# A two-layer diffusion step with expert layers: the sample tiles of layer 1 prepared in two halves instead of one pass

## The edit

The mixer of layer 1 for the sample tiles, the scores and the routing ran once over four tiles. Now they run in two passes. The first takes in tiles 1, 2 and 3 (projections, norms), gives attention, pooling, output projection, scores and routing for tiles 1 and 2. The second takes in tile 4 and gives the same for tiles 3 and 4, with the projections of tiles 2 and 3 kept from the first. The weights `odd_w_in`, `odd_w_out` and `peer_w_q` of layer 1 are loaded in each pass. The wait for the fourth summed tile of layer 0 stands before the routing of each pass (for the first pass it stood before the projection of tile 4). The copy of the gate of layer 1's expert part, which all sample tiles share, is put behind that wait. Buffers in the arena are laid out anew. `experts` now takes a piece of the chain behind every 4 rows in every tile that has pieces; before it was 8 rows in the sample tiles, and in tile 0 of layer 0 a pace of 1, 4 or 2 for u and 2 for v.

```diff
-        def modulate(l, which, tiles, norm, part=None):
-
-
-            part = part or tiles
-            first = part[0] == tiles[0]
+        def modulate(l, which, tiles, norm, keep_gate=True):
+
+
+            part = tiles
...
-                if not first:
-                    return
...
-                if first:
-                    dve.wait_ge(*mods_in)
-                    nc.vector.scalar_tensor_tensor(mod[:, 1], mod[:, 1], 1.0, norm_row, ALU.add, ALU.mult).then_inc(*dve_did.up())
-                if which:
+                dve.wait_ge(*mods_in)
+                nc.vector.scalar_tensor_tensor(mod[:, 1], mod[:, 1], 1.0, norm_row, ALU.add, ALU.mult).then_inc(*dve_did.up())
+                if which and keep_gate:
                     nc.vector.tensor_copy(gates[:, c], mod[:, 2]).then_inc(*dve_did.up())
...
-        def mixer1(tiles, parts):
-            T = len(tiles) * P
-            n_t = len(tiles)
-            prompt = tiles == PROMPT
-            hT_ready = yield from modulate(1, 0, tiles, I["norm_mix"], parts[0])
-            zo = view("Z", 0, n_t * ODD_IN).rearrange("p (t n) -> p t n", t=n_t)
+        def mixer1(own, new, seen):
+
+            T = len(own) * P
+            n_t = len(own)
+            prompt = own == PROMPT
+            last_t = seen[-1]
+            hT_ready = yield from modulate(1, 0, new, I["norm_mix"])
+
+            def zo(t):
+                return view("Z", ODD_IN * max(t - 1, 0), ODD_IN)
             pool_m = view("TMP", 0, 3072).rearrange("p (m w s) -> p m w s", m=6, w=4)
             plT = view("TMP", 3072, 512)
             gain_q, gain_k = view("TMP", 4352, 64), view("TMP", 4416, 64)
-            pw_sb = aux(tiles, 2304, 512).rearrange("p (w d) -> p w d", w=4)
+            pw_sb = view("Z", 5120, 512).rearrange("p (w d) -> p w d", w=4)
...
             rows_in = ld.now()
-            z_all, qk_ready = [], []
             pace[0] = 4
-            for part in parts:
-                if part != parts[0]:
-
-                    while tiles_summed[0] < len(SAMPLE):
-                        yield
-                    hT_ready = yield from modulate(1, 0, tiles, I["norm_mix"], part)
-                places = [t - tiles[0] for t in part]
-                for col0, n in ((0, 512), (512, 256), (768, 512)):
-                    yield from project(I["odd_w_in"][0], col0, n, places, lambda t, col0=col0, n=n: zo[:, t, col0:col0 + n], hT_ready)
-                z_ready = last_emptied(state["items"] - 1)
-                z_all += z_ready
-                meet("v")
-                qk_ready = yield from qk_norm_rope(lambda n: zo[:, places[n], :], part, [(8, gain_q), (2, gain_k)], aux(tiles, 0, 640), z_ready + [rows_in])
+            for col0, n in ((0, 512), (512, 256), (768, 512)):
+                yield from project(I["odd_w_in"][0], col0, n, range(len(new)), lambda b, col0=col0, n=n: zo(new[b])[:, col0:col0 + n], hT_ready)
+            z_ready = last_emptied(state["items"] - 1)
+            meet("v")
+            qk_ready = yield from qk_norm_rope(lambda b: zo(new[b]), new, [(8, gain_q), (2, gain_k)], view("Z", 7168, 640), z_ready + [rows_in])
...
-                        for m in z_all + [rows_in]:
+                        for m in z_ready + [rows_in]:
                             pe.wait_ge(*m)
                     open_bank(pe, i)
-                    for t in range(n_t):
-                        srcs = [(t, 0 if prompt else 1 if t == 0 else 3 if t == n_t - 1 else 2)]
-                        if t:
+                    for b, t in enumerate(own):
+                        srcs = [(t, 0 if prompt else 1 if t == SAMPLE[0] else 3 if t == SAMPLE[-1] else 2)]
+                        if not prompt and t > SAMPLE[0]:
                             srcs.append((t - 1, 4))
-                        if t < n_t - 1:
+                        if not prompt and t < SAMPLE[-1]:
...
+            n_k = len(seen) + 1
             kdup = view("TMP", 1024, n_k * 256).rearrange("p (t n r d) -> p t n r d", t=n_k, n=2, r=2)
...
-            qT = (view("Z", 5120, 2048) if not prompt else view("Z", 2048, 512)).rearrange("p (b t) -> p b t", b=4)
-            yield from transposes([[zo[:, t, b * P:(b + 1) * P] for b in range(4)] for t in range(n_t)],
+            qT = view("Z", 7168, 4 * T).rearrange("p (b t) -> p b t", b=4)
+            yield from transposes([[zo(t)[:, b * P:(b + 1) * P] for b in range(4)] for t in own],
                                   lambda t: qT[:, :, t * P:(t + 1) * P], qk_ready)
 
-            kT = aux(tiles, 0, 2 * n_k * P).rearrange("p (n t) -> p n t", n=2)
+            kT = view("Z", 6144, 2 * n_k * P).rearrange("p (n t) -> p n t", n=2)
...
-            oc = aux(tiles, 1536, 512)
+            oc = view("Z", 5632, 512)
...
+                lo, hi = max(t - 1, seen[0]), min(t + 1, last_t)
                 nkb = hi - lo + 2
-                masks = ([1] if t else []) + ([nkb - 1] if t < n_t - 1 else [])
-                return ([(0, n_t * P, P), (P, lo * P, (nkb - 1) * P)], nkb, masks,
-                        [vc1] + [zo[:, b, 640:768] for b in range(lo, hi + 1)])
+                masks = ([1] if t > SAMPLE[0] else []) + ([nkb - 1] if t < SAMPLE[-1] else [])
+                return ([(0, len(seen) * P, P), (P, (lo - seen[0]) * P, (nkb - 1) * P)], nkb, masks,
+                        [vc1] + [zo(b)[:, 640:768] for b in range(lo, hi + 1)])
...
-            yield from attention([(t, pair) for t in range(n_t) for pair in range(4)], scores, weights, values, keep)
+            yield from attention([(t, pair) for t in own for pair in range(4)], scores, weights, values, keep)
             meet()
-            yield from out_project(I["odd_w_out"][0], tiles, lambda k: ocT[:, k, :] if k < 4 else odT[:, k - 4, :], [])
+            yield from out_project(I["odd_w_out"][0], own, lambda k: ocT[:, k, :] if k < 4 else odT[:, k - 4, :], [])
...
+        def score_block(n_t, n, blk):
+
+            if n_t != 2:
+                return view("Z", n * 2048 + blk * 512, 512)
+            if n == 0:
+                return view("Z", 5120 + blk * 512, 512)
+            return view("MOD", 512 + blk * 512, 512) if blk < 3 else view("Z", 7168, 512)
+
+        def score_list(n_t, n, b):
+            return score_block(n_t, n, b // 4)[:, b % 4 * P:(b % 4 + 1) * P]
+
         def route_scores(l, tiles, ready):
 
             T, n_t = len(tiles) * P, len(tiles)
-            s_all = view("Z", 0, n_t * 2048).rearrange("p (t n) -> p t n", t=n_t)
...
-        def prepare_experts(l, tiles):
-            ready = yield from modulate(l, 1, tiles, I["norm_ffn"])
+        def prepare_experts(l, tiles, keep_gate=True):
+            ready = yield from modulate(l, 1, tiles, I["norm_ffn"], keep_gate)
             yield from route_scores(l, tiles, ready)
...
             while tiles_summed[0] < len(SAMPLE) - 1:
                 yield
-            yield from mixer1(SAMPLE, [SAMPLE[:-1], SAMPLE[-1:]])
-            yield from prepare_experts(1, SAMPLE)
-            for n, t in enumerate(SAMPLE):
-                yield from route(1, t, n, 4)
+            for own, new, seen in (([1, 2], [1, 2, 3], [1, 2, 3]), ([3, 4], [4], [2, 3, 4])):
+                yield from mixer1(own, new, seen)
+                yield from prepare_experts(1, own, keep_gate=False)
+                while tiles_summed[0] < len(SAMPLE):
+                    yield
+                if own[0] == SAMPLE[0]:
+                    @block.vector
+                    def _(dve):
+                        link(dve, dve_did, nc.vector.tensor_copy(gates[:, 1], mod[:, 2]))
+                for n, t in enumerate(own):
+                    yield from route(1, t, n, 2)
 
         def prompt1():
-            yield from mixer1(PROMPT, [PROMPT])
+            yield from mixer1(PROMPT, PROMPT, PROMPT)
...
         while (0, SAMPLE[0]) not in routed:
             next(beside)
         for t in SAMPLE:
-            experts(0, t, beside, lambda: 8, lambda: 8)
-        experts(0, 0, beside, lambda: pace[0], lambda: 2)
+            experts(0, t, beside, lambda: 4, lambda: 4)
+        experts(0, 0, beside, lambda: 4, lambda: 4)
         for t in SAMPLE:
-            experts(1, t, beside, lambda: 8, lambda: 8)
+            experts(1, t, beside, lambda: 4, lambda: 4)
```

More of the change, by code:

```diff
@@ L1395, in _ @@
                     sp.wait_ge(*qk_ready[0])
-                    sp.dma_start(O["new_win_k"].rearrange("b e t h d -> (b e t) (h d)"), zo[:, 0, 512:640]).then_inc(*st.up())
-                    sp.dma_start(O["new_win_v"].rearrange("b e t h d -> (b e t) (h d)"), zo[:, 0, 640:768]).then_inc(*st.up())
-            n_k = n_t + 1
+                    sp.dma_start(O["new_win_k"].rearrange("b e t h d -> (b e t) (h d)"), zo(0)[:, 512:640]).then_inc(*st.up())
+                    sp.dma_start(O["new_win_v"].rearrange("b e t h d -> (b e t) (h d)"), zo(0)[:, 640:768]).then_inc(*st.up())
+            n_k = len(seen) + 1
             kdup = view("TMP", 1024, n_k * 256).rearrange("p (t n r d) -> p t n r d", t=n_k, n=2, r=2)
```

(34 more changed lines are left out.)

3 lines of the change are left out of this document (1 added, 2 removed).

## What the kernel has to compute

```python
def sink_attention(q, k_ctx, v_ctx, sink, k_lat=None, v_lat=None):
    scale = WIN_DH ** -0.5
    l = q.shape[1]
    n_ctx = k_ctx.shape[1]
    local = k_lat is not None
    span = Q_BLOCK + 2 * WINDOW
    if local:
        pad = ((0, 0), (WINDOW, WINDOW), (0, 0), (0, 0))
        kp = jnp.pad(k_lat, pad)
        vp = jnp.pad(v_lat, pad)

    def block(qb, j):
        s = [jnp.einsum('bqngd,bknd->bngqk', qb, k_ctx, preferred_element_type=F32) * scale]
        if local:
            start = j * Q_BLOCK
            kl = lax.dynamic_slice_in_dim(kp, start, span, axis=1)
            vl = lax.dynamic_slice_in_dim(vp, start, span, axis=1)
            qpos = start + jnp.arange(Q_BLOCK)
            kpos = start - WINDOW + jnp.arange(span)
            ok = (jnp.abs(qpos[:, None] - kpos[None, :]) <= WINDOW) & (kpos >= 0)[None, :] & (kpos < l)[None, :]
            sl = jnp.einsum('bqngd,bknd->bngqk', qb, kl, preferred_element_type=F32) * scale
            s.append(jnp.where(ok, sl, NEG_INF))
        sk = jnp.broadcast_to(sink.astype(F32)[None, :, :, None, None], s[0].shape[:-1] + (1,))
        p = jax.nn.softmax(jnp.concatenate(s + [sk], axis=-1), axis=-1).astype(v_ctx.dtype)
        o = jnp.einsum('bngqk,bknd->bqngd', p[..., :n_ctx], v_ctx)
        if local:
            o = o + jnp.einsum('bngqk,bknd->bqngd', p[..., n_ctx:n_ctx + span], vl)
        return o

    return sweep_blocks(block, q)

def pool_mixer(u, w, scale):
    bn, l, _ = u.shape
    uf = u.astype(F32)
    cs = jnp.pad(jnp.cumsum(uf, axis=1), ((0, 0), (1, 0), (0, 0)))
    t = jnp.arange(l)
    parts = []
    for gi, wl in enumerate(POOL_WINDOWS):
        lo = jnp.clip(t - wl // 2, 0, l)
        hi = jnp.clip(t + wl - wl // 2, 0, l)
        csg = cs[:, :, gi * POOL_GROUP:(gi + 1) * POOL_GROUP]
        mean = (csg[:, hi] - csg[:, lo]) / (hi - lo).astype(F32)[None, :, None]
        parts.append(mean - uf[:, :, gi * POOL_GROUP:(gi + 1) * POOL_GROUP])
    pooled = jnp.stack(parts, axis=2)
    y = jnp.einsum('blgc,gcd->blgd', pooled, w.astype(F32)).reshape(bn, l, MIX_HALF) * scale.astype(F32)
    return y.astype(u.dtype)

def peer(h, w_q, sub_keys, u_tab, v_tab):
    bn, l, d = h.shape
    t = bn * l
    x = h.reshape(t, d)
    q = (x @ w_q).reshape(t, PEER_HEADS, 2, PEER_DK_HALF)
    s = jnp.einsum('thcd,hckd->thck', q, sub_keys, preferred_element_type=F32)
    s1, i1 = lax.top_k(s[:, :, 0], PEER_TOPK)
    s2, i2 = lax.top_k(s[:, :, 1], PEER_TOPK)
    cand = (s1[..., :, None] + s2[..., None, :]).reshape(t, PEER_HEADS, PEER_TOPK * PEER_TOPK)
    cidx = (i1[..., :, None] * PEER_NKEYS + i2[..., None, :]).reshape(t, PEER_HEADS, PEER_TOPK * PEER_TOPK)
    best, pos = lax.top_k(cand, PEER_TOPK)
    idx = jnp.take_along_axis(cidx, pos, axis=-1)
    gate = jax.nn.softmax(best, axis=-1)
    nc = t // PEER_CHUNK

    def chunk(args):
        xc, ic, gc = args
        a = jax.nn.gelu(jnp.einsum('td,thkd->thk', xc, jnp.take(u_tab, ic, axis=0), preferred_element_type=F32))
        return jnp.einsum('thk,thkd->td', (gc * a).astype(v_tab.dtype), jnp.take(v_tab, ic, axis=0))

    out = lax.map(chunk, (x.reshape(nc, PEER_CHUNK, d),
                          idx.reshape(nc, PEER_CHUNK, PEER_HEADS, PEER_TOPK),
                          gate.reshape(nc, PEER_CHUNK, PEER_HEADS, PEER_TOPK)))
    return out.reshape(bn, l, d).astype(h.dtype)

def odd_mixer(h, i, P, rope, cache):
    bn, l, _ = h.shape
    z = h @ P['odd_w_in'][i]
    nq = WIN_HEADS * WIN_DH
    nkv = WIN_KV_HEADS * WIN_DH
    q, k, v, u = jnp.split(z, [nq, nq + nkv, nq + 2 * nkv], axis=-1)
    q = rms_norm(q.reshape(bn, l, WIN_KV_HEADS, WIN_GROUP, WIN_DH), P['win_q_norm'][i])
    k = rms_norm(k.reshape(bn, l, WIN_KV_HEADS, WIN_DH), P['win_k_norm'][i])
    v = v.reshape(bn, l, WIN_KV_HEADS, WIN_DH)
    sink = P['win_sink'][i].reshape(WIN_KV_HEADS, WIN_GROUP)
    if cache is None:
        o_c = sink_attention(q, k, v, sink)
    else:
        cos, sin = rope['win']
        o_c = sink_attention(apply_axial_rope(q, cos, sin), cache['win_k'][:, i].astype(k.dtype),
                             cache['win_v'][:, i].astype(v.dtype), sink, apply_axial_rope(k, cos, sin), v)
    o_d = pool_mixer(u, P['pool_w'][i], P['pool_scale'][i])
    out = jnp.concatenate([o_c.reshape(bn, l, MIX_HALF).astype(o_d.dtype), o_d], axis=-1) @ P['odd_w_out'][i]
    state = (k, v) if cache is None else None
    return out, state

def trunk_layer(x, l, mod, P, rope, cache):
    shift_m, scale_m, gate_m, shift_f, scale_f, gate_f = jnp.split(mod, 6, axis=-1)
    h = rms_norm(x, P['norm_mix'][l]) * (1.0 + scale_m) + shift_m
    if l % 2 == 0:
        o, st = even_mixer(h, l // 2, 0.8 - 0.6 * math.exp(-0.3 * l), P, rope, cache)
    else:
        o, st = odd_mixer(h, l // 2, P, rope, cache)
    x = x + gate_m * o
    h = rms_norm(x, P['norm_ffn'][l]) * (1.0 + scale_f) + shift_f
    x = x + gate_f * peer(h, P['peer_w_q'][l], P['peer_sub_keys'][l], P['peer_u'][l], P['peer_v'][l])
    return x, st
```

## The kernel as it stood

| what | value |
| --- | --- |
| median of 3 runs | 5650.41 us |
| lowest to highest | 5639.48 to 5655.66 us |
| the profiled execution's own time | 5645.68 us |
| its span in the trace | 5643.9 us |
| VectorE busy | 3470.1 us (61%) |
| TensorE matmul busy | 2742.9 us (49%) |
| GpSimd busy (issue of gathers) | 2578.6 us (46%) |
| moved by the gather queue | 1342.34 MB in 368640 packets |
| moved by the queue of the plain DMAs | 199.50 MB |

### Its profile

How to read it: one execution, slowest core, us unless ns; L and a number is a source line. 1 busy time by engine, 2 the same in 40 slices (tenths; PEclk the granted TensorE clock), 3 DMA queues, 4 the chain that set the end, 5 groups by cost and what they waited for, 6 DMA issues and landing times.

```text
span 5643.9 us, 31416 instructions
## 1 busy us (share of the span) xinstructions
PE 2742.9 (49%) x7999; PEld 1250.4 (22%) x7999; DVE 3470.1 (61%) x6785; ACT 665.1 (12%) x1658; POOL 2578.6 (46%) x2564
## 2 busy tenths in 40 slices
PE   7756567305408615516564387901611833705327
PEld 1433333101102212203312243400200312301102
DVE  6031532598894576594624763199797577696784
ACT  1111221001001101101101131100100200101001
POOL 0000000156756647665322462045754765767776
PEclk9668558758859858858887698955965966958769
DMA  5231002288988999999586794168998999999999
GB/s 199 104 76 55 2 30 82 101 316 321 338 305 327 369 322 378 388 376 349 200 312 225 269 326 158 52 251 287 352 331 304 365 394 386 367 358 394 411 391 369
DMA packets 462313, 1543.67 MB, mean 274 GB/s; under 512 B 48604, under 2 KB 62044, under 8 KB 457772
## 3 DMA queue, kind: packets, MB, share of 16 engines
q0 software_dynamic: 368640, 1342.34, 63.1%
q1 hardware_dynamic: 93512, 199.50, 10.2%
HBM read 1529.38 MB, written 12.29 MB: 273 GB/s over the span
## 4 chain that ended last, share of the span: by engine, by line
DVE 28%; PE 25%; DMA 21%; POOL 15%; issue 8%; ACT 2%; SPq 1%; DVEq 1%; POOLq 0%; ACTq 0%
POOL arena L1764 15%; DVE arena L1807 14%; DMA arena<-in_peer_v_dram,arena 6%; DMA arena<-in_peer_u_dram,arena 6%; PE ps L1612 4%; PE ps L662 3%; PE ps L1884 3%; DMA arena<-in_ada_w_dram 3%; PE ps L772 2%; PE ps L1885 2%; PE ps L314 2%; PE ps L811 2%; DMA arena<-in_odd_w_in_dram 2%; PE ps L1185 1%; DVE arena L1563 1%
## 5 line engine op out<-in xcount | busy, mean ns | idle before, releaser
L1764 POOL DMA_INDIRECT arena<-in_peer_u_dram,arena x1280 | 1223.1, 956 | 2435.9 <-DVE arena L1730 1446.9
L1764 POOL DMA_INDIRECT arena<-in_peer_v_dram,arena x1280 | 1355.3, 1059 | 615.3 <-issue 321.7
L1807 DVE CUSTOM_DVE_ANT_0 arena<-arena,ps 128x1024 f32<-128x1024 f32 x1280 | 1503.2, 1218 | 205.6 <-DMA arena<-in_peer_u_dram,arena 114.2
L1896 DVE SCALAR_TENSOR_TENSOR arena<-arena 128x1024 f32<-128x1024 f32 x640 | 822.1, 1285 | 705.9 <-DMA arena<-in_peer_v_dram,arena 669.4
L1884 PE MATMUL ps<-arena 128*128 128x512 f32 x1280 | 726.0, 650 | 381.2 <-DMA arena<-in_peer_v_dram,arena 344.2
L1885 PE MATMUL ps<-arena 128*128 128x512 f32 x1280 | 670.6, 606 | 0.0
L1907 PE MATMUL ps<-arena 128*128 128x512 bf16 x20 | 9.0, 549 | 995.1 <-DVE arena L1807 995.1
L1877 ACT ACTIVATE arena<-arena 128x128 f32<-128x128 f32 x640 | 252.8, 401 | 1155.1 <-PE ps L1885 1153.8
L1884 PEld LDWEIGHTS ps<-arena 128*128 128x128 f32 x1280 | 203.3, 193 | 802.9 <-DMA arena<-in_peer_v_dram,arena 543.9
L1612 PE MATMUL ps<-arena 128*128 128x512 f32 (+1 forms) x1024 | 292.3, 447 | 67.9 <-DMA arena<-in_peer_w_q_dram 67.9
L1885 PEld LDWEIGHTS ps<-arena 128*128 128x128 f32 x1280 | 249.6, 195 | 318.8 <-issue 318.8
(11 more groups left out here) (231 smaller groups left out, 2717.0 us busy)
## 6 DMA issues: line engine op xcount, KB each, us to landing
arena<-in_ada_w_dram SPq DMA_DIRECT2D x24, 2048.0 KB, 9.1
arena<-in_peer_w_q_dram SPq DMA_DIRECT2D x16, 2048.0 KB, 15.4
arena<-in_peer_u_dram,arena POOLq DMA_INDIRECT x1280, 6.8
arena<-in_peer_v_dram,arena POOLq DMA_INDIRECT x1280, 6.4
arena<-in_even_w_in_dram SPq DMA_DIRECT2D x8, 2048.0 KB, 16.8
arena<-mod_rows SPq DMA_DIRECT2D x8, 1536.0 KB, 6.8
arena<-in_odd_w_in_dram SPq DMA_DIRECT2D x6, 2048.0 KB, 17.2
arena<-s_in SPq DMA_DIRECT2D x4, 2048.0 KB, 12.2
```

What stands on the lines that cost most here:

```text
L1764: nc.gpsimd.indirect_dma_start(out=ring[:, j, :], out_offset=None, in_=table, in_offset=bass.IndirectOffsetOnAxis(ap=expert[:, t, n:n + 1] ...
L1807: nc.vector.tensor_tensor_reduce(ring[:, j, :], ring[:, j, :], h_banks, 1.0, 0.0, ALU.mult, ALU.add, kept).then_inc(u_used, 1)
L1896: nc.vector.scalar_tensor_tensor(acc, ring[:, j, :], wslot[:, parity, j:j + 1], acc, ALU.mult, ALU.add).then_inc(acc_used, 1)
```

## On the chip

The edit hardly moved the run time (-0.4%).

The kernel took 5620.17 us (median of 7 runs, 5607.19 to 5629.48) against 5639.48 us for the kernel before on the same chip (5633.0 to 5655.66). The ratio is 0.996, with a 95% interval of 0.9943 to 0.9978: faster by 0.4%, clear of the noise but far under the forecast gain. The forecast was 5350 us, with a range of 5220 to 5480. That is 38.5 us apart where the medians are 19 us apart, mostly because the traced execution after the change was the fastest of its seven.

What follows compares the result with a forecast made beforehand. It took how fast gathered rows come and go as the bound, interrupted by two holes. 5650 - 359 (holes) - 100 (stalls) + 140 (shared engines) + 40 (reloading) = 5371, taken as 5350 us, range 5220 to 5480.

Steps and rivals of the forecast that it cites:

- The two holes in the gathers: Gathers stop 76 us for the prompt's layer 0 routing and 283 us for layer 1's tile 1; both go, 359 us.
- the prompt tile of layer 0: This tile took 625 us, 165 us of it stalls; some 100 us go as heavy work is spread over more tiles.
- what is given back: Work of the 283 us hole now shares engines with gathers: 140 us charged, plus 40 us for reloading weights.
- the larger hole: The 283 us before layer 1's tile 1 is routed; TensorE busy 194 us, VectorE 87 us; half of 281 us charged.
- 40 us for reloading weights: Loading the weights again, about 15 MB, adds 40 us.
- 21 us more off: The terms summed to 5371 us, but the forecast took 5350 us.
- four v rows on TensorE: Four of each eight v rows cost TensorE about 2.5 us each, so its work beside v rows costs nearly its length.
- VectorE work beside u rows: A u row costs VectorE 1.22 us against 1.36 us of DMA, so VectorE work there costs nearly its length.
- The way to the other side: Pieces wait on weights or another engine, the ring drains, nine tiles lose 45 us each: 5690 us; slower had chance 0.06.

## Review

### Why most of the forecast gain did not come

**The main cause.** The two holes in the gathers, 359 us together, did close. The work that had filled them, and more of the other work in the early tiles, then stood beside gathers, and the gathers lost 321 us there: the stretches in which v rows are gathered grew by 290 us, those of u rows by 31 us. GpSimd's waits for free ring slots show the same, 323 us more. What is left is 38 us between first and last gather, and 0.4% in the measured time. Each part of the change was also run by itself. A piece of the other work behind every 4 gathered rows, with the undivided pass, lengthened the v stretches by 110 us; the two passes at the old paces (8 rows in the sample tiles) did so by 175 us. Each alone made the kernel slower (5746.3 and 5677.1 us against 5641.53), since 303 and 251 us of holes were left; only together do they close them. Where the extra time lies by tile differs, so the two numbers are no split of the 290 us.

**What held: the holes.** The forecast took 359 us off, and the trace shows 358.8 us.

**What held: the prompt tile of layer 0.** It was to lose about 100 us of stalls, as heavy work was spread over more tiles, and lost 117 us (606 to 489). It has 65 pieces of the chain beside it, where it had 107. The gain was paid for elsewhere: the four tiles ahead of it took over that work.

**The step that failed: what is given back.** The forecast charged half of the work seen in the larger hole, 140 us, plus 40 us for reloading weights. Against these 180 us the tiles other than layer 0's prompt tile gave back 438 us: 383 us in the four sample tiles of layer 0 and 55 us in layer 1. The sum so comes to -359 - 117 + 438 = -38 us, where the forecast had -279 us and then took 21 us more off without a reason. The forecast counted engine time in the larger hole alone, and missed two things. First, it saw that the early tiles draw twice the pieces, but charged nothing for that: each sample tile of layer 0 now draws 65 pieces, before 33 (50 in the last, with those that were due before its hole ended). In the third tile 32 of the 65 are empty, because the chain waits there for that tile's own sum, so half of the pieces of that tile do nothing. In all, 419 pieces that hold work lie beside gathers, before 340 (and 61 in the holes). The number is not all: with the undivided pass and a piece behind every 4 rows it was 348, and the stretches still grew by 144 us. Second, a piece holds its engines in their order, and its waits count as well as its work. The 40 us for reloading can't be told apart from this in any run; the queue of plain DMAs did move 219.36 MB instead of 199.50, 20 MB more where 15 were forecast.

**Which engine was priced wrongly.** The forecast took four v rows on TensorE as 10 of the 10.9 us that DMA needs for eight rows, so that further TensorE work there would cost nearly its length. In the v stretch without pieces TensorE is busy 126 of 172 us, 7.9 us for eight rows. With 138.5 us of matmuls that add zeros put beside v rows, the stretches grew by 25 us, 18% of it and little more than they differ by from run to run; with 268.9 us of reductions on VectorE whose result is not used they grew by 147 us, 55% of it. The other half of the step, that VectorE work beside u rows costs nearly its length, was not tested by itself.

**The way to the other side that the forecast named.** Each piece would wait for weights or for another engine, and nine tiles would lose 45 us each, in total 5690 us. That is 70 us above the measured time, the forecast 270 us below it. Its size came nearer, its distribution did not hold: seven tiles have pieces, and the four sample tiles of layer 0 lost 96 us each. Its mechanism is a part of what happened, as the waits below show.

**How a denser pace costs, in rows.** The timeline of VectorE in the first tile's v stretch, kernel after (start us, us, engine, line, operation, [idle before it]); only the v rows (L1895) are shown, and between them lies one piece of routing:

```profile
1422.52 2.67 DVE L1895 SCALAR_TENSOR_TENSOR arena<-arena 128x1024 f32<-128x1024 f32 x2 [0.33 <-DVE arena L1557]
...
1430.51 2.67 DVE L1895 SCALAR_TENSOR_TENSOR arena<-arena 128x1024 f32<-128x1024 f32 x2 [0.30 <-DVE arena L1557]
...
1438.52 2.68 DVE L1895 SCALAR_TENSOR_TENSOR arena<-arena 128x1024 f32<-128x1024 f32 x2 [0.33 <-DVE arena L1557]
```

From one start to the next are 8.0 us for 4 gathered rows, 2.67 us for its two v rows and 5.3 us for the piece. VectorE doesn't wait for a row here. Eight rows so take 16.0 us, while a tile without pieces needs 172 us for 128 rows, 10.8 us for eight. The kernel before in the same stretch:

```profile
1348.52 1.28 DVE L1896 SCALAR_TENSOR_TENSOR arena<-arena 128x1024 f32<-128x1024 f32 x1 [0.33 <-DVE arena L1566]
1351.36 1.28 DVE L1896 SCALAR_TENSOR_TENSOR arena<-arena 128x1024 f32<-128x1024 f32 x1 [1.55 <-DMA arena<-in_peer_v_dram,arena]
1354.11 1.28 DVE L1896 SCALAR_TENSOR_TENSOR arena<-arena 128x1024 f32<-128x1024 f32 x1 [1.47 <-DMA arena<-in_peer_v_dram,arena]
1356.63 1.28 DVE L1896 SCALAR_TENSOR_TENSOR arena<-arena 128x1024 f32<-128x1024 f32 x1 [1.24 <-DMA arena<-in_peer_v_dram,arena]
...
1361.13 1.28 DVE L1896 SCALAR_TENSOR_TENSOR arena<-arena 128x1024 f32<-128x1024 f32 x1 [0.33 <-DVE arena L1566]
```

One piece for eight rows (another part of the routing, 3.2 us long): 12.6 us from start to start, and VectorE has time to wait for three rows. At the 10.8 us of a tile without pieces its four rows of 1.28 us leave it 5.7 us, so by VectorE's time alone one piece of 5.3 us would fit into a round of eight rows and a second wouldn't. That is an estimate: the round shown with one shorter piece took 12.6 us, not 10.8, so even one piece has a price. By the same count TensorE has less time left, 2.9 us of 10.8, and it is the added work above that singles out VectorE, not the busy shares. Moving one v row of eight from TensorE to VectorE, which the forecast's own reasoning about TensorE would have called a relief, made the kernel 76 us slower. The granted clock fell there too, from 0.743 to 0.717, so not all of the 76 us need be VectorE's. With a piece behind every 8 v rows, every 4 u rows, the v stretches fell by 251 us and the u stretches rose by 236 us; as pieces had also moved from v to u rows, this doesn't show that wide spacing pays.

**How a piece's waits cost, in rows.** The longest wait of GpSimd in the v stretches, on its timeline, and what TensorE did meanwhile:

```profile
2469.97 1.32 POOL L1763 DMA_INDIRECT arena<-in_peer_v_dram,arena  x1 [49.15 <-PE ps L1884]
```

```profile
2412.44 9.90 PE L314 MATMUL ps<-arena 128*2 128x512 f32 x16 [4.96 <-DMA arena<-in_ada_w_dram]
...
2427.14 9.38 PE L314 MATMUL ps<-arena 128*2 128x512 f32 x16 [3.86 <-DMA arena<-in_ada_w_dram]
...
2437.40 7.03 PE L314 MATMUL ps<-arena 128*2 128x512 f32 x16
...
2454.48 7.03 PE L314 MATMUL ps<-arena 128*2 128x512 f32 x16 [0.34 <-DMA arena<-in_ada_w_dram]
...
2466.05 2.05 PE L1883 MATMUL ps<-arena 128*128 128x512 f32 x2 [3.06 <-ACT arena L1876]
```

These modulation matmuls (L314) were placed beside u rows, where TensorE has no rows of its own. They waited for their 2 MB weight loads, TensorE fell behind, and it worked them off while the v rows stood in the ring behind them: 49.15 us without a gather. It is the third tile of layer 0, whose v stretch has only empty pieces; it took 219 us, and less this wait that is 170 us, the time of a v stretch without pieces. In the v stretches of the kernel after, waits of GpSimd of 8 us or more sum to 229 us, before to 82 us; those of 2 to 8 us to 239 us, before 119 us (summed from its timeline). The Trainium skill says, under PSUM — Partial Sum Buffer, Engine vs sequencer instructions, that ScalarE, VectorE and GpSimd are strict FIFO and that matmuls start and complete in program order; the rows agree, as no v row passed the waiting L314.

**Did density or the work itself cost?** Both. With the pieces of layer 1 spread at one in 8 rows over four tiles, not two, that layer took 49 us less than its 1977 us, and the kernel took 5571.35 us, 1.2% under the kernel before. But u stretches take no free work: in the u stretch of the first tile VectorE is busy 259 of 279 us, and with 43 more pieces beside u rows, taken from beside v rows, the u stretches grew by 236 us. The Trainium skill says, under Perfetto Trace Analysis, Optimization Strategy, that where the most-contended engine changes over time, interleaving those regimes may improve performance. Here the trace bears it out by a little only: the hole's work and the gather tiles share VectorE's and TensorE's order, and 38 of 359 us were gained.

**What stays open.** How the 290 us in v stretches divide between VectorE's time, waits for weights and waits of one engine of a piece for another; pieces differ, and what each kind costs was not measured. With the two passes at the old paces, 115 of the 175 us came in one v stretch, of layer 0's prompt tile, with as many pieces as before. Why work on VectorE costs more beside v rows than work on TensorE, which is the busier of the two there, is argued from rows and not shown. The slopes (55% for VectorE, 18% for TensorE) were measured at the pace of 4 only, in one trace each.

### What to carry to other kernels

Price work that is to be hidden by what it costs in the stretch where it will stand, and not by busy shares: here TensorE was the busier engine beside v rows, yet added work cost three times more on VectorE. Adding a known amount of work without use on one engine, and reading how much longer the stretch gets, gives that price. Count the waits too: an engine that works in order stalls the stream behind it, here for 49 us. Count how many pieces land in each tile before and after, since closing a hole by drawing work earlier makes every earlier tile fuller and leaves later ones empty; here the last three tiles ran at the floor of 336 us while the first took 550 us. A change of two parts, placement and pace, deserves a run of each part alone: here each was a loss, and only both together were a gain.

### What the runs showed of the hardware

TensorE's granted clock in the u stretch without any matmul was 0.50, the lower level (1.2 GHz). In the v stretch after it, where matmuls kept it busy 201 of 271 us, it was 0.87, most of the way to the upper level (2.4 GHz). Over the whole span it was 0.743. With a quarter of TensorE's v rows moved to VectorE it was 0.717, and the mean v matmul on L1883 took 729 ns instead of 661: a quarter fewer v matmuls took 240 us less, not a quarter of 1424 us. A short starvation shows too. On TensorE's timeline of the kernel after, a pair of v matmuls that had waited 3.20 us for its row took 2.07 us, twice the pair three microseconds on:

```profile
1432.14 2.07 PE L1883 MATMUL ps<-arena 128*128 128x512 f32 x2 [3.20 <-DMA arena<-in_peer_v_dram,arena]
...
1435.47 1.02 PE L1883 MATMUL ps<-arena 128*128 128x512 f32 x2
```

The windows around it show why; the granted clock is the third number from the end:

```profile
1428.50:1432.10 3.60, 0.44 (x2) 0.00 (x0) 3.13 (x8) 0.00 (x0) 0.97 (x2) 0.96 0.91 311
1432.10:1435.40 3.30, 3.26 (x4) 1.51 (x5) 3.23 (x9) 0.60 (x2) 2.83 (x2) 0.53 0.61 191
1435.40:1439.00 3.60, 1.95 (x5) 0.57 (x3) 3.17 (x12) 0.80 (x2) 1.87 (x2) 1.00 0.92 310
```

It fell to 0.53 after TensorE had been busy 0.44 us of 3.60, and was back at 1.00 afterwards. So a wait in the v rows, as here, also slows the first rows behind it; what that sums to was not measured.
